# A two-layer decoder trunk: five orderings changed inside its mixers

## The diff under test

Five orderings are changed, and no arithmetic.

1. The load of the second half of the cached memory values (`mem_v`) waited until the first half's attention output had been transposed; it now waits only for the last matmuls that read the buffer.
2. VectorE computes the low part of the convolution output (`ocl`) at the end of its work for unit z9, not within z10.
3. The values of the last job (sample window attention) are formed between the two tiles of unit z18 (place 20 of the list), not behind it, and ScalarE copies their output between the copies of the two tiles.
4. Tiles 3 and 4 of the memory projection go to banks 6 and 7, and tiles 5 to 7 take the turns of tiles 0 to 2 in banks 0 to 2's rotation; the next transposes wait until tile 4 was merged.
5. The matmuls that sum six of the eight residual tiles for the norm stand two rows (six matmuls) later in the last `wo` tile.

```diff
--- before.py
+++ after.py
@@ -199,6 +199,9 @@
 
 
 SLOTS = beside_units()
+LAST_VALUES = ("pv", NJ - 1)
+BETWEEN_TILES = next(i for i in SLOTS if LAST_VALUES in SLOTS[i])
+assert SLOTS[BETWEEN_TILES] == [LAST_VALUES] and layer_units(0)[BETWEEN_TILES][0] == "z"
 EVENTS = [x[1:] for w in sorted(SLOTS) for x in SLOTS[w] if x[0] == "event"]
 N_EVENTS = len(EVENTS)
 EVENT_NO = {e: n for n, e in enumerate(EVENTS)}
@@ -215,6 +218,12 @@
     else:
         OUTS += [("wo", 2 * _u[2]), ("wo", 2 * _u[2] + 1)]
 OUT_NO = {o: n for n, o in enumerate(OUTS)}
+
+
+MEM_BORROWS = {OUT_NO["pmem", 3]: 6, OUT_NO["pmem", 4]: 7}
+MEM_LAST = range(OUT_NO["pmem", 5], OUT_NO["pmem", KD - 1] + 1)
+BEFORE_MEM = [e[1:] for w in sorted(SLOTS) if w < layer_units(0).index(("pmem", 0, 0)) for e in SLOTS[w] if e[0] == "event"][-1]
+AFTER_MEM = EVENTS[EVENTS.index(BEFORE_MEM) + 1]
 
 
 OUT_SIGNAL, _mid = {}, 0
@@ -575,7 +584,10 @@
 
         def out_bank(l, q):
 
-            return 3 if (l, q) == (1, 3) else (l * len(OUTS) + q) % 3
+            if q in MEM_BORROWS:
+                return MEM_BORROWS[q]
+            turn = l * (len(OUTS) - len(MEM_BORROWS)) + q - (len(MEM_BORROWS) if q >= MEM_LAST[0] else 0)
+            return 3 if (l, q) == (1, 3) else turn % 3
 
         def attention_out(j):
 
@@ -826,7 +838,7 @@
                 load_mem_k(l, 1)
                 pool.wait_ge(tr_mm, e0 + EVENT_NO[("memk", 1, 1)] + 1)
                 pool.dma_start(wstage[:, :, :], A["cache_win_k"][l].rearrange("b j h d -> j b (h d)")).then_inc(ld_wink, 16)
-                pool.wait_ge(pv_mm, j0 + 3)
+                pool.wait_ge(pvt_mm, 2 * l + 1)
                 load_mem_v(l, 1)
                 pool.wait_ge(sc_mm, j0 + 4)
                 pool.dma_start(win_v[:, :, :], A["cache_win_v"][l].rearrange("b j h d -> j b (h d)")).then_inc(ld_winv, 16)
@@ -1082,7 +1094,11 @@
                     hi(n + AHEAD)
                     if u[0] == "z":
                         z_copy(l, 2 * u[2])
+                        if i == BETWEEN_TILES:
+                            o_copy(l, NJ - 1)
                         z_copy(l, 2 * u[2] + 1)
+                        if i == BETWEEN_TILES:
+                            continue
                         if u[2] == 9:
                             act.wait_ge(conv_done, l + 1)
                             act.activation(och[:, :, :], hbc[:, 4:6, :], ACT.Copy).then_inc(och_done, 1)
@@ -1393,13 +1409,13 @@
                                 ).then_inc(ulast_done, 1)
 
             def merge(l, kind, f):
-                n = l * len(OUTS) + OUT_NO[(kind, f)]
+                out = ps[:, out_bank(l, OUT_NO[(kind, f)]), 0:T]
                 wait_out(dve, l, (kind, f))
                 if kind == "pconv":
-                    dve.scalar_tensor_tensor(merged[:, f, :], gate[:, f, :], 1.0, ps[:, n % 3, 0:T],
+                    dve.scalar_tensor_tensor(merged[:, f, :], gate[:, f, :], 1.0, out,
                                              ALU.add, ALU.mult).then_inc(merge_done, 1)
                 else:
-                    link(dve.scalar_tensor_tensor(gate[:, f, :], gate[:, f, :], 1.0, ps[:, n % 3, 0:T], ALU.add, ALU.mult))
+                    link(dve.scalar_tensor_tensor(gate[:, f, :], gate[:, f, :], 1.0, out, ALU.add, ALU.mult))
                     dve.tensor_tensor(merged[:, f, :], merged[:, f, :], gate[:, f, :], ALU.add).then_inc(merge_done, 1)
 
             def merged_lo(l, f):
@@ -1429,9 +1445,8 @@
                     dve.tensor_tensor(x[:, f, :], x[:, f, :], out, ALU.add).then_inc(resid, 1)
 
             def residual(l, f):
-                n = l * len(OUTS) + OUT_NO[("wo", f)]
                 wait_out(dve, l, ("wo", f))
-                add_out(2 * l, f, ps[:, n % 3, 0:T])
+                add_out(2 * l, f, ps[:, out_bank(l, OUT_NO[("wo", f)]), 0:T])
 
             def layer_norm(L, vec):
 
@@ -1508,10 +1523,6 @@
                         memory()
                     if u == ("z", l, 8):
                         conv(l)
-                    if u == ("z", l, 10):
-                        dve.wait_ge(och_done, l + 1)
-                        dve.tensor_tensor(ocl[:, :, :], hbc[:, 4:6, :], och[:, :, :].bitcast(F32), ALU.subtract).then_inc(ocl_done, 1)
-                        dve.wait_ge(ocl_done, l + 1)
                     if u == ("z", l, 8):
                         last_rows(l)
                     if pending is not None:
@@ -1523,6 +1534,10 @@
                         elif work[0] == "scores":
                             scores(l, work[1])
                             pending = work[1]
+                    if u == ("z", l, 9):
+                        dve.wait_ge(och_done, l + 1)
+                        dve.tensor_tensor(ocl[:, :, :], hbc[:, 4:6, :], och[:, :, :].bitcast(F32), ALU.subtract).then_inc(ocl_done, 1)
+                        dve.wait_ge(ocl_done, l + 1)
                     if u[0] == "wo":
                         if u[2] == 1:
                             shift_first(2 * l)
@@ -1862,6 +1877,8 @@
                 else:
                     pe.wait_ge(mem_cp, len(MEM_UNITS))
                     pe.wait_ge(vconst, 1)
+                if e == AFTER_MEM:
+                    pe.wait_ge(merge_done, l * len(MERGES) + MERGE_NO[OUTS[max(MEM_BORROWS)]] + 1)
                 if kind == "memk":
                     if r == 0:
                         pe.wait_ge(ld_memk, 16 * (2 * l + g + 1))
@@ -1988,7 +2005,10 @@
 
                 if q < 3:
                     return
-                kind, f = OUTS[q - 3]
+                if q in MEM_BORROWS:
+                    pe.wait_ge(tr_cp, l * N_EVENTS + EVENT_NO[BEFORE_MEM] + 1)
+                    return
+                kind, f = OUTS[q - 5 if q in MEM_LAST else q - 3]
                 if kind == "z":
                     pe.wait_ge(z_cp, l * 38 + f + 1)
                 elif kind == "wo":
@@ -2095,7 +2115,7 @@
                                 if k == 0:
                                     free_bank(l, qs[m])
                                 c = slice(256 * k + 128 * m, 256 * k + 128 * m + 128)
-                                last = product(ps[:, (l * len(OUTS) + qs[m]) % 3, 0:T], wh[:, c], wl[:, c],
+                                last = product(ps[:, out_bank(l, qs[m]), 0:T], wh[:, c], wl[:, c],
                                                xh[:, k, :], xl[:, k, :], k == 0, k == KD - 1)
                                 if m == 0 and k == KD - 1:
                                     last.then_inc(out_mm, 1)
@@ -2103,13 +2123,15 @@
                         q = OUT_NO[tile]
                         free_bank(l, q)
                         for k in range(kn):
-                            if u == ("wo", l, 3) and m == 1 and k == KD - 3:
+                            if u == ("wo", l, 3) and m == 1 and k == KD - 1:
                                 first_sums(2 * l)
                             c = slice(width * k + 128 * m, width * k + 128 * m + 128)
-                            last = product(ps[:, (l * len(OUTS) + q) % 3, 0:T], wh[:, c], wl[:, c],
+                            last = product(ps[:, out_bank(l, q), 0:T], wh[:, c], wl[:, c],
                                            ah[:, k, :], al[:, k, :], k == 0, k == kn - 1)
                         if m < len(tiles) - 1:
                             last.then_inc(out_mm, 1)
+                        if m == 0 and i == BETWEEN_TILES:
+                            values(l, NJ - 1)
                         if m == 0 and u == ("wo", l, 1):
                             first_mean(2 * l)
                     if l == 0 or i > 1:
@@ -2121,7 +2143,7 @@
                         continue
                     if l == 0 and i == 1:
                         memory()
-                    for work in SLOTS.get(i, ()):
+                    for work in SLOTS.get(i, ()) if i != BETWEEN_TILES else ():
                         if work[0] == "pv":
                             values(l, work[1])
                         elif work[0] == "turn":
```

## The computation

```python
def _mixer(x, w_in, conv_w, sink, p_attn, p_conv, p_mem, w_o, mem_k, mem_v, buf_k, buf_v, buf_conv):
    q, k, v, h, g_b, g_c, qm, gate_a, gate_c, gate_m = _split_in(x @ w_in)
    ...
        o_a, nk, nv = _window_attn_prompt(q, k, v, sink)          # window of 128, with sinks
    ...
    u_ext = jnp.concatenate([u_prev, g_c * h], axis=1)
    o_c = g_b * _short_conv(u_ext, conv_w)
    o_m = _mem_attn(qm.reshape(b, t, MEM_HEADS, HEAD_DIM), mem_k, mem_v)   # 256 memory tokens
    merged = (jax.nn.sigmoid(gate_a) * (o_a @ p_attn)
              + jax.nn.sigmoid(gate_c) * (o_c @ p_conv)
              + jax.nn.sigmoid(gate_m) * (o_m @ p_mem))
    ...
    return merged @ w_o, nk, nv, new_conv
```

## Baseline

| | before |
|---|---|
| median of 3 runs | 1574.89 us |
| the runs | 1570.21 to 1576.28 us |
| span of the profiled execution | 1570.4 us |
| TensorE matmul busy | 1528.1 us (97%), 9069 instructions |
| VectorE busy | 1113.2 us (71%) |
| ScalarE busy | 923.3 us (59%) |
| GpSimd busy | 145.8 us (9%) |
| mean granted TensorE clock | 0.991 |
| chain that ended last | PE 94%, DVE 2%, ACT 1%, DMA 1%, issue 1% |

### Its profile

How to read it: one execution, slowest core, us unless ns; L and a number is a source line. 1 busy time by engine, 2 the same in 40 slices (tenths; PEclk the granted TensorE clock), 3 DMA queues, 4 the chain that set the end, 5 groups by cost and what they waited for, 6 DMA issues and landing times.

```text
span 1570.4 us, 22870 instructions
## 1 busy us (share of the span) xinstructions
PE 1528.1 (97%) x9069; PEld 1350.7 (86%) x9069; DVE 1113.2 (71%) x1024; ACT 923.3 (59%) x962; POOL 145.8 (9%) x182
## 2 busy tenths in 40 slices
PE   8999999999999999999999999999999999999996
PEld 7999899899999898999678888888888888888785
DVE  5546647634443645566698888888888888889987
ACT  5544444533323654443577777777777777767775
POOL 3203003300002103000340000000000000020000
PEclk9999999999999999999999999999999999999998
DMA  9836534595444445342689999999999999999981
GB/s 321 274 121 184 158 108 134 205 386 160 141 135 155 127 155 155 121 121 81 225 329 392 394 387 370 380 383 388 377 347 383 384 387 370 352 388 379 390 306 61
DMA packets 226425, 416.62 MB, mean 265 GB/s; under 512 B 8592, under 2 KB 110368, under 8 KB 224752
## 3 DMA queue, kind: packets, MB, share of 16 engines
q1 hardware_dynamic: 217712, 383.28, 69.1%
q0 software_dynamic: 8608, 31.89, 5.7%
HBM read 393.99 MB, written 23.11 MB: 266 GB/s over the span
## 4 chain that ended last, share of the span: by engine, by line
PE 94%; DVE 2%; ACT 1%; DMA 1%; issue 1%; POOL 0%; SPq 0%; DVEq 0%; POOLq 0%; ACTq 0%
PE ps L1806 13%; PE ps L1808 12%; PE ps L1807 12%; PE ps L2312 11%; PE ps L2314 10%; PE ps L2313 10%; PE ps L2296 5%; PE ps L2298 5%; PE ps L2297 5%; PE ps L2323 1%; DMA mem_v<-in_cache_mem_v_dram 1%; PE ps L1900 1%; PE ps L1871 1%; PE ps L1841 0%; PE ps L1842 0%
## 5 line engine op out<-in xcount | busy, mean ns | idle before, releaser
L1254 DVE TENSOR_TENSOR low<-raw,high 128x2048 fp32r<-128x2048 f32 x264 | 603.7, 2291 | 88.3 <-ACT high L918 86.9
L918 ACT ACTIVATE high<-raw 128x2048 fp32r<-128x2048 f32 x264 | 505.9, 1919 | 199.4 <-PE ps L2314 126.4
L1264 DVE TENSOR_TENSOR low<-raw,high 128x2048 fp32r<-128x2048 f32 (+1 forms) x91 | 206.0, 2267 | 203.6 <-ACT high L911 203.5
L1806 PE MATMUL ps<-xh,high 128*128 128x320 f32 x1088 | 341.5, 314 | 6.5 <-DVE xl L1461 5.8
L1807 PE MATMUL ps<-xh,low 128*128 128x320 f32 x1088 | 336.5, 309 | 0.0
L1808 PE MATMUL ps<-xl,high 128*128 128x320 f32 x1088 | 336.4, 309 | 0.0
L2312 PE MATMUL ps<-high,xeh 128*128 128x512 f32 (+1 forms) x768 | 291.9, 380 | 2.5 <-ACT row_f L1183 2.5
L2314 PE MATMUL ps<-high,xel 128*128 128x512 f32 (+1 forms) x768 | 288.8, 376 | 0.0
L2313 PE MATMUL ps<-low,xeh 128*128 128x512 f32 (+1 forms) x768 | 287.6, 375 | 0.0
L911 ACT ACTIVATE high<-raw 128x2048 fp32r<-128x2048 f32 (+1 forms) x91 | 172.2, 1893 | 155.0 <-PE ps L1808 128.1
L1806 PEld LDWEIGHTS ps<-xh,high 128*128 128x128 f32 x1088 | 204.8, 188 | 13.8 <-issue 11.3
(11 more groups left out here) (367 smaller groups left out, 1615.6 us busy)
## 6 DMA issues: line engine op xcount, KB each, us to landing
raw<-in_exp_w_gate_dram SPq DMA_DIRECT2D x88, 1024.0 KB, 7.7
raw<-in_exp_w_up_dram SPq DMA_DIRECT2D x88, 1024.0 KB, 7.7
raw<-in_exp_w_down_dram SPq DMA_DIRECT2D x88, 1024.0 KB, 7.1
raw<-in_w_in_dram SPq DMA_DIRECT2D x37, 1024.0 KB, 5.3
ybuf<-zeros POOLq DMA_DIRECT2D x12, 1024.0 KB, 18.3
raw<-in_ffn_w_gate_dram SPq DMA_DIRECT2D x11, 1024.0 KB, 5.4
raw<-in_ffn_w_up_dram SPq DMA_DIRECT2D x11, 1024.0 KB, 5.6
raw<-in_w_o_dram SPq DMA_DIRECT2D x8, 1024.0 KB, 5.0
```

Of the source, the lines that this page charges most:

```text
L918: act.activation(high[(N_DENSE + m) % HI_RING][:, :], raw_moe[s][:, :], ACT.Copy).then_inc(hi_done, 1)
L1254: dve.tensor_tensor(low_moe[s][:, :], raw_moe[s][:, :], high[(N_DENSE + m) % HI_RING][:, :].bitcast(F32), ALU.subtract).then_inc(lo_done, 1)
L1264: dve.tensor_tensor(low[n % RING][:, cols], raw[n % RING][:, cols], high[n % HI_RING][:, cols].bitcast(F32), ALU.subtract).then_inc(lo_don ...
L1806: pe.matmul(out, wh, ah, start=first, stop=False)
```

## A guess before measuring

TensorE was taken to bound the kernel in both mixers. Pauses of 10.5 us and an estimated 4.5 us of clock made 15 us of gain, giving 1560 us, range 1553 to 1568.

## On the chip

Change in run time: -0.8%.

| | before | after |
|---|---|---|
| median | 1572.65 us (6 runs, 1568.75 to 1576.28) | 1560.42 us (6 runs, 1555.29 to 1561.50) |
| ratio | | 0.992, 95% interval 0.9905 to 0.9934 |
| span of the profiled execution | 1570.4 us | 1554.1 us |
| the profiled execution's own time | | 1555.89 us |
| mean granted clock in it | 0.991 | 0.996 |

The kernel is faster by 0.8%, 12.2 us between the medians. The two profiled spans differ by more, 16.3 us: of the six timed executions after, two took 1555.3 and 1555.9 us at a mean clock of 0.996 and four took 1560.2 to 1561.5 us at 0.992, and the profile is one of the two.

What follows compares the result with a forecast made beforehand.

Steps and rivals of the forecast that it cites:

- the pause behind the values: Attention projection, both layers: 1.8 us each waiting for ScalarE's copy and VectorE's subtraction of the last values; 3.6 us go.
- A pause costs its length and a stretch at or near half clock behind it: TensorE in the mixers: behind three of the pauses touched the clock is at or near half speed, losing 5.9 us.
- 4.5 us of clock come back: Behind three removed pauses: of 5.9 us lost to the lower clock, an estimated 4.5 us returns.
- the three stretches that the prediction read: Behind three pauses: 4.9 us at clock 0.50, 5.2 at 0.67, 4.3 at 0.60, losing 2.5, 1.7 and 1.7 us.
- The wait for the memory values, 2.8 us, goes: Cached memory values, both layers: TensorE's 2.8 us wait goes, since the load starts a whole unit earlier.
- The wait put down to the weights' low part is really the convolution's: Mixers: 1.2 us listed for the weights' low part is the convolution's low part behind it, and goes.
- The merges' 2.5 us shrink by 2.0: Memory projection merges: two more banks let TensorE run ahead, saving an estimated 2.0 of 2.5 us; VectorE's lag partly remains.
- The sums' 0.9 us go: Residual sums for the norm: TensorE's 0.9 us of waits over both layers goes.
- All on the path that ends the kernel: Whole kernel: all 15 us shorten it, since the expert stage behind is fed by TensorE's pace and merely starts earlier.
- The way to a slower kernel: Last gate unit: values wait some 2 us for probability copies, clock drops 5 us per layer; 1584 us; slower 0.03.

## Review

### Why the prediction was right, and where its sum was off

The prediction was 1560 us, from 15 us of gain on a median of 1574.9 us. The kernel takes 1560.42 us, but the gain is 12.2 us (10.4 to 14.9 by the interval of the ratio): the six runs of the kernel before had a median of 1572.65 us, 2.2 lower than the three that the prediction started from. So the time was met closer than the reasoning earned, which was luck, and the gain was overrated by about a quarter. With what the runs show, the sum is 3.6 us for the pause behind the values, about 3.0 for load and low part together, 1.4 for the merges and 0.9 for the sums, 8.9 us of waits (10.5 were predicted), and about 2 us of clock (4.5 were predicted): 11 of the 12.2 measured, the rest within the interval.

**The main cause.** The values of the last attention job, moved between the two tiles of the last gate unit, bring about half of the gain, and are its largest part: made alone in the old kernel the move gave a ratio of 0.9961 (0.9948 to 0.9974), about 6 us, and with it alone undone in the new kernel the ratio went back from 0.992 to 0.9963, where the old kernel is 1. Before, TensorE stood 1.8 us in each layer between those values and the attention projection, since ScalarE (0.8 us) and VectorE (0.9 us) still had to split that very output. Now both do it while TensorE multiplies a tile that doesn't need it.

**A pause costs its length and a stretch at or near half clock behind it.** This held, and it is what made a rearrangement of 3.6 us worth more. In the old kernel's profile the granted clock stood at 0.67 (layer 0) and 0.50 (layer 1) over some 5 us behind the two pauses, which is the lower of its two levels (1.2 of 2.4 GHz) for all or most of that time; in the new one it is 1.00. With the pause filled by 11 matmuls whose result nobody reads, the projection started no earlier, the clock stayed at 1.00 in both layers, and the kernel took 1569.47 instead of 1571.43 us (ratio 0.9988, 0.9978 to 0.9997). The Trainium skill, in "TensorE: Matmul & The Clock Gate", section "What's actually happening", says that the clock follows how busy the engine has been of late; the trace agrees. The Trainium skill's section "HAM oscillation — how this bites in real kernels" on the same page describes pauses between groups of matmuls that cost a cold start each. Its pauses are waits of about 3 to 5 us for a DMA; here pauses of 1.8 us did so in both layers.

**4.5 us of clock come back.** This term was too large; about 2 us did. In the profiled pair the three stretches that the prediction read (2.5, 1.7 and 1.7 us lost) are all gone, but that profile of the old kernel, with a mean clock of 0.991, isn't its average execution. Over 40 executions of the old kernel the mean clock is 0.9920, over six of the new one 0.9933: of some 1570 us that is 12.6 and 10.4 us lost, an estimate, 4.5 to 6 of each behind TensorE's last matmul, where they cost nothing. What the pause behind the values costs in clock came out differently in the two kernels: taken away from the old kernel it gave back 1.4 us by the mean clocks (0.9920 to 0.9928), and put back into the new one it cost 4.6 (0.9933 to 0.9904), both estimates. Why it differs wasn't tested. In single profiles, layer 0 lost 1.7 us behind this pause in all four that have it; layer 1 lost 1.7 in two and more in two, as in the old kernel with the early load, where 6 us hold 23 matmuls:

```profile
714.00:720.00 6.00, 6.00 (x23) 6.00 (x24) 0.98 (x2) 1.28 (x2) 0.00 (x0) 0.50 0.90 336
```

All four of these profiles have a mean clock of 0.990 or 0.991, though, where 22 of the old kernel's 40 executions have 0.993 or 0.994: whether those lose as much behind the pauses isn't shown.

The stretch behind the load's wait did not appear when the load was put back. The other stretches in which TensorE works lie around the layer norms, which the change doesn't address, and they come and go: behind the same pause of 3.41 us in the first norm the clock was full in the new kernel's profile and down in that of the same kernel with the load late. Windows of 10 us behind that place (length; busy PE, PEld, DVE, ACT, POOL with instructions; granted clock, DMA share, GB/s), first the new kernel, where the pause ends at 273.7 us, then the one with the load late, where it ends at 275.8:

```profile
276.00:286.00 10.00, 10.00 (x67) 9.77 (x68) 7.62 (x14) 7.03 (x12) 0.00 (x0) 1.00 0.01 2
```

```profile
276.00:286.00 10.00, 10.00 (x53) 10.00 (x54) 7.89 (x19) 8.33 (x14) 0.00 (x0) 0.75 0.01 2
```

That is 53 matmuls for 67 in a stretch where TensorE is busy throughout, 10 x (1 - 0.75) = 2.5 us, in one place. The two kernels differ ahead of it only in when that load is issued and in the 2 us by which they are apart. It fits the two groups of runs of the new kernel, two at a mean clock of 0.996 and four at 0.992; that this place alone makes the difference between them wasn't shown. The Trainium skill's section "What's actually happening" in "TensorE: Matmul & The Clock Gate" says that the gate's sampling doesn't start with the kernel, so that the same kernel counts a different number of slow matmuls at its start from run to run. Here executions of one kernel differ too (a mean clock of 0.988 to 0.994 in the old one), and the profiles show such a difference in mid-kernel.

**The wait for the memory values, 2.8 us, goes.** It went, but it wasn't worth that, and this is the step that failed. Made alone in the old kernel, the earlier load changed nothing (ratio 0.9996, 0.9985 to 1.0007): in layer 1 the convolution projection then waited 1.3 us for its low part, which had been made under the wait for the load. In the old kernel that subtraction began at 619.1 us and took 0.8 us, while TensorE waited for the load until 619.7. The two waits were in a row on one path, and the wait list named only the first. The profiles with the four combinations show it, as waits of TensorE for the load plus waits for the low part (us):

| | layer 0 | layer 1 |
|---|---|---|
| both late (the old kernel with the pause filled) | 0.5 + 1.2 | 0.2 + 1.1 |
| load early alone | 0 + 1.7 | 0 + 1.3 |
| low part early, load late (the three small parts alone) | 0.5 + 0 | 1.4 + 0 |
| both early (the new kernel) | 0 | 0 |

The old kernel's own profile has 2.3 + 0 in layer 1, one us more than two others with the same order of these two, so the price of 2.8 was in part that of one execution too. In the time of the kernel the earlier load can't be seen beside the other parts either: the new kernel takes 1560.02 us without it and 1560.42 us with it, in two sets of runs, although 1.6 us of waits came back.

**The wait put down to the weights' low part is really the convolution's.** Right. The subtraction for it followed that of the weights on VectorE, and with it made one unit ahead the wait is gone, in layer 1 the hidden one too.

**The merges' 2.5 us shrink by 2.0.** They shrank by 1.4, to 1.1 us. The reason given was the right one: the two more banks let TensorE run to the end of the memory projection, and the next gate unit then meets VectorE, whose two instructions per tile take 0.93 us from tile to tile where TensorE's six matmuls take 0.88. Some 0.56 us is left there in each layer, as TensorE's timeline of the new kernel shows for layer 1 (in brackets the idle time ahead and what ended it):

```profile
665.31 0.39 PE L1821 MATMUL ps<-xh,high 128*128 128x320 f32 x1 [0.56 <-DVE merged L1419]
```

**The sums' 0.9 us go.** They did. The low part one unit ahead, the two more banks and the later sums, without the other two parts, gave a ratio of 0.9968 (0.9955 to 0.9982), about 5 us, a little above the 3.5 us of waits that the trace shows gone.

**All on the path that ends the kernel.** This held. Made alone, the moved values gave 0.39%, the three small parts 0.32% and the earlier load 0.04%, 0.75% together, and the whole gave 0.8%, each with 0.11 to 0.15 either way: no part's gain is seen to be swallowed behind the mixers. The new kernel's profile has 1.0 us more of waits at the norms' low parts (6.8 for 5.8) and 0.4 us more at the router's (2.1 for 1.7), but so has the old kernel with the pause filled, in which nothing there is changed. So these aren't removed waits that came back.

**The way to a slower kernel**, values that wait in mid-unit for ScalarE's copies of the probabilities, didn't open: no such wait is in the list of the new kernel.

### What to carry to other kernels

Where a short dependent piece of work (a copy and a subtraction on other engines) stands between two long matmul runs, put its producer before the last independent tile, not behind it; here 3.6 us of pause saved gave 6 to 7 us, more than its length, since the clock fell behind these pauses of 1.8 us. Before crediting a wait, look at what the other engines finish during it: a wait for a load can hide the next one, and then the waits go only when both causes are removed. And compare a profiled pair by its waits rather than its spans, where stretches of low clock come and go between executions; a single wait for a load varies too (0.2, 0.5 and 2.3 us in three profiles with the same order).

### What was not expected of the hardware

The length of a pause alone doesn't tell whether it costs clock. The one of 3.4 us in the first norm cost nothing in the new kernel's profile and from about 1.6 us upwards in the five others that have it at this length, while those of 1.8 us behind the last values cost clock in both layers of all four profiles that have them. Matmuls whose result is thrown away kept the clock at 1.00 through a wait that they didn't shorten, and the kernel took 2 us less that way (0.5 to 3.5 by the interval). And a mean clock counts time in which TensorE has nothing to do: behind its last matmul lie 6.0 of the 14 us that the old kernel's profile lost by it, and 4.5 of the 6 of the new one's.
